# A mixture-of-experts trunk on one core: the first pair's tokens and the last pair's output through TensorE instead of through memory

## The diff under test

The first pair's tokens are no longer gathered: DVE builds a matrix `pick` of tokens by slots, with the norm's factor in it, and TensorE multiplies `h` by it (`first_tokens`). The last pair's output is no longer scattered: GpSimd builds a matrix of slots weighted for each token, TensorE turns it and multiplies the pair's output by it (`last_rows`), and DVE adds the result to `h` from the PSUM banks (`from_banks`). The rows of the other pairs are read back from `y_rows` when pair 14's scatter has landed (`from_memory`), with weights that are zero for rows of the last pair; `y_rows` is filled with zeros once at the start. Tokens of pair n+1 instead of n+2 are turned during pair n. ScalarE and DVE wait for GpSimd's matrix before the loop. The overflow path is moved ahead of the last pair, and the splitting of the gate weights behind it. The load of pair 2's weights no longer waits for gathers.

```diff
-    back = [cut(XT - 2 * (3 - b) * D, 2, D) for b in range(3)]
+    back = [cut(at, 2, D) for at in (LATENT + DC * D, ARENA, ARENA + 2 * D, ARENA)]
...
+                if L == 0:
+                    sp.wait_ge(const_ready.sem, 1)
+                    for k in range(2 * NT):
+                        sp.dma_start(y_rows[k * P:(k + 1) * P], zeros).then_inc(y_zeroed, 16)
...
-                for b in range(2):
-                    sp.wait_ge(x_got[b].sem, x_got[b].at(L, 16))
...
-                pg_v = io["w_pg"].rearrange("l (p c) n -> l p c n", c=DC)
-                for k in range(2):
-                    cols = slice(k * HALF, (k + 1) * HALF)
-                    sp.dma_start(w_g[:, :, cols], pg_v[L][:, :, cols]).then_inc(w_g_in[k].sem, 16)
-                sp.wait_ge(dn_done.sem, dn_done.at(L, PAIRS))
...
+                load_gates(0)
                 sp.wait_ge(x_over.sem, x_over.at(L, 1))
-                for t in range(NT):
-                    if t == NT - 1:
-                        sp.dma_start(emb[:, 0], emb_v[0]).then_inc(emb_in[0].sem, 16)
-                        sp.wait_ge(h_moe.sem, h_moe.at(L, 1))
-                    sp.dma_start(back[t % 3], y_rows.rearrange("(a t p) d -> t p a d", a=2, p=P)[t]).then_inc(back_in[t].sem, 16)
-
+                for b in range(2):
+                    sp.wait_ge(y_stored[b].sem, y_stored[b].at(L, 16 * (PAIRS // 2 - b)))
+                load_back(0)
+                load_back(1)
+                load_gates(1)
+                load_back(2)
+                sp.wait_ge(dn_done.sem, dn_done.at(L, PAIRS))
+                sp.dma_start(emb[:, 0], emb_v[0]).then_inc(emb_in[0].sem, 16)
+                sp.wait_ge(h_moe.sem, h_moe.at(L, 2))
+                load_back(3)
                 for t in range(1, NT):
                     sp.dma_start(emb[:, t], emb_v[t]).then_inc(emb_in[t].sem, 16)
...
-                for n in range(4):
+                for n in range(1, 3):
                     gather(n)
+
+                def do(ins):
+                    ins.then_inc(step.add(L), 1)
+                    step.wait(L)
+
+                pool.wait_ge(g_flip.sem, g_flip.at(L, 2))
+                alone(pool)
+                do(pool.tensor_tensor(last_c.rearrange("p (a t) e -> p a t e", a=2), chosen[:, :, :, NE - 2:NE],
+                                      top_w[:].unsqueeze(3).to_broadcast([P, 2, NT, 2]), ALU.mult))
+                pool.tensor_tensor(last_prod.rearrange("p a k s -> p (a k) s"), sel_rank.rearrange("p k (e s) -> p (k e) s", e=2),
+                                   last_c.rearrange("p k e -> p (k e)").unsqueeze(2).to_broadcast([P, 4 * NT, SLOT]), ALU.mult
+                                   ).then_inc(step.add(L), 1)
+                do(pool.tensor_tensor(kept, chosen[:, :, :, NE - 2], chosen[:, :, :, NE - 1], ALU.add))
+                do(pool.tensor_scalar(back_w, rank_f[:], float(SLOT), -1.0, ALU.is_lt, ALU.mult))
+                do(pool.tensor_tensor(kept, kept, back_w, ALU.mult))
+                do(pool.tensor_scalar(kept, kept, 1.0, None, ALU.add))
+                do(pool.tensor_tensor(back_w, kept, top_w[:], ALU.mult))
+                pool.wait_ge(slots_ready.sem, slots_ready.at(L, 1))
+                alone(pool)
+                pool.tensor_tensor(last_sel.rearrange("p t (e s) -> p (t e) s", e=2), last_prod[:, 0], last_prod[:, 1],
+                                   ALU.add).then_inc(last_ready.sem, 1)
+                if L == 0:
+                    pool.wait_ge(y_zeroed, 16 * 2 * NT)
...
-                for n in range(PAIRS):
-                    if n + 4 < PAIRS:
-                        gather(n + 4)
+                for n in range(PAIRS - 1):
+                    if n + 3 < PAIRS:
+                        gather(n + 3)
...
+                act.wait_ge(last_ready.sem, last_ready.at(L, 1))
+                alone(act)
+                with act.Fori(0, PAIRS // 2 - 1) as i:
...
+                pair(PAIRS - 1, 1)
+                for c in range(5):
+                    gate_high(0, c)
+                mean_square(2, 0, h_moe, 1)
+                for c in range(5, DC):
+                    gate_high(0, c)
+                ple_high(0)
+                mean_square(2, 1, h_moe, 2)
                 for c in range(DC):
                     gate_high(1, c)
-                mean_square(2, 0, h_moe, 1)
-                mean_square(2, 1, h_moe, 2)
-                ple_high(0)
                 mean_square(2, 2, h_moe, 3)
...
+                dve.tensor_tensor(weigh.rearrange("p (a t) e -> p a t e", a=2), chosen[:, :, :, 0:2], rstd[:, NT:2 * NT].unsqueeze(1).unsqueeze(3).to_broadcast([P, 2, NT, 2]),
+                                  ALU.mult).then_inc(step.add(L), 1)
...
+                do(dve.tensor_tensor(sel_prod.rearrange("p a k s -> p (a k) s"), sel_rank.rearrange("p k (e s) -> p (k e) s", e=2),
+                                     weigh.rearrange("p k e -> p (k e)").unsqueeze(2).to_broadcast([P, 4 * NT, SLOT]), ALU.mult))
+                dve.tensor_tensor(pick.rearrange("p t (e s) -> p (t e) s", e=2), sel_prod[:, 0], sel_prod[:, 1], ALU.add).then_inc(pick_ready.sem, 1)
...
+                dve.wait_ge(last_ready.sem, last_ready.at(L, 1))
+                alone(dve)
...
+                pair(PAIRS - 1, 1, False)
+
+                def from_memory(t):
                     dve.wait_ge(back_in[t].sem, back_in[t].at(L, 16))
-                    dve.scalar_tensor_tensor(h[:, t], back[t % 3][:, 0], top_w[:, 0, t:t + 1], h[:, t], ALU.mult,
-                                             ALU.add).then_inc(step.add(L), 1)
-                    step.wait(L)
-                    dve.scalar_tensor_tensor(h[:, t], back[t % 3][:, 1], top_w[:, 1, t:t + 1], h[:, t], ALU.mult,
-                                             ALU.add).then_inc(h_moe.sem, 1)
+                    for a in range(2):
+                        dve.scalar_tensor_tensor(h[:, t], back[t][:, a], back_w[:, a, t:t + 1], h[:, t], ALU.mult,
+                                                 ALU.add).then_inc(step.add(L), 1)
+                        step.wait(L)
+
+                def from_banks(t):
+
+                    dve.wait_ge(last_done.sem, last_done.at(L, t + 1))
+                    dve.tensor_tensor(h[:, t], h[:, t], ps2(2 * (t % 3) if t < 3 else 2, D), ALU.add).then_inc(h_moe.sem, 1)
...
+                from_memory(0)
+                from_banks(0)
+                for c in range(5):
+                    gate_low(0, c)
                 scaled(2, 0)
-                combine(1)
+                for c in range(5, DC):
+                    gate_low(0, c)
                 ple_split(0)
-                for c in range(5, DC):
+                from_memory(1)
+                from_banks(1)
+                for c in range(2):
                     gate_low(1, c)
                 scaled(2, 1)
-                combine(2)
+                for c in range(2, DC):
+                    gate_low(1, c)
+                from_memory(2)
+                from_banks(2)
+                ple_split(1)
                 scaled(2, 2)
-                combine(3)
-                ple_split(1)
+                from_memory(3)
+                from_banks(3)
                 scaled(2, 3)
...
+                def first_tokens():
+
+                    pe.wait_ge(pick_ready.sem, pick_ready.at(L, 1))
+                    for c in range(DC):
+                        for t in range(NT):
+                            last = pe.matmul(ps(c // 4, P, off=(c % 4) * P), h[:, t].rearrange("p (q c) -> p q c", c=DC)[:, :, c], pick[:, t],
+                                             start=(t == 0), stop=(t == NT - 1))
+                        if c % 4 == 3:
+                            last.then_inc(g_flip.sem, 1)
...
+                        tokens(n + 1, 1 - b)
...
+                first_tokens()
...
+                pe.wait_ge(last_ready.sem, last_ready.at(L, 1))
+                for t in range(NT):
+                    last = pe.transpose(ps(4, P, off=t * P), last_sel[:, t], ident[:])
+                last.then_inc(last_flip.sem, 1)
+                pair(PAIRS - 1, (PAIRS - 1) // RING, (PAIRS - 1) % 6, False, True)
+                pe.wait_ge(y_act.sem, y_act.at(L, PAIRS))
+                pe.wait_ge(y_dve.sem, y_dve.at(L, PAIRS))
+                pe.wait_ge(last_turned.sem, last_turned.at(L, 1))
+
+                def last_rows(t, b):
+
+                    for half in range(2):
+                        last = pe.matmul(ps(b + half), last_T[:, t], y_out[1][:, half * HALF:(half + 1) * HALF], start=True, stop=True)
+                    last.then_inc(last_done.sem, 1)
+
+                for t in range(NT - 1):
+                    last_rows(t, 2 * t)
                 turn_tile(2, 0, 0)
...
+                    if k == 0:
+                        pe.wait_ge(h_moe.sem, h_moe.at(L, 2))
+                        last_rows(NT - 1, 2)
                     if k % 2 == 0 and t < NT - 1:
-                        if t:
```

(91 more changed lines are left out.)

103 lines of the change are left out of this document (53 added, 50 removed).

## The computation

```python
def hier_moe(x, w_rg, b_rg, w_re, b_re, w_gate, w_up, w_down):
    ...
    combine = jnp.sum(jax.nn.one_hot(expert_id, N_EXPERTS, dtype=jnp.float32) * top_w[..., None], axis=1)
    y = jnp.zeros_like(tf)
    for e in range(N_EXPERTS):
        hid = jax.nn.silu(t @ w_gate[e]) * (t @ w_up[e])
        y = y + combine[:, e:e + 1] * (hid @ w_down[e]).astype(jnp.float32)
...
    for i in range(DEPTH):
        ...
        h = h + mixed @ w_out[i]
        h = h + hier_moe(rmsnorm(h, g_moe[i]), ...)
        gate = jax.nn.sigmoid((rmsnorm(h, g_ple[i]) @ w_pg[i]).astype(jnp.float32))
        h = h + (gate * (p[i] @ w_pe[i]).astype(jnp.float32)).astype(h.dtype)
    return rmsnorm(h, g_final)
```

## The kernel as it stood

| what | value |
| --- | --- |
| time, median of 3 | 1343.86 us (1342.4 to 1344.16) |
| the profiled execution | 1348.19 us, span 1346.2 us |
| PE busy | 1135.2 us (84%) |
| DVE busy | 508.8 us (38%) |
| ACT busy | 375.3 us (28%) |
| POOL busy | 207.6 us (15%) |
| share of the chain that ended last | PE 58%; DMA 20%; DVE 11%; ACT 6% |
| DMA engines, first four of 40 slices | 8210 (tenths) |

### Its profile

One profiled execution on the slowest core, in us unless ns is written; L12 is line 12 of the kernel. 1 busy time (PEld: TensorE's weight loads), 2 busy tenths in 40 slices (PEclk: granted clock), 3 DMA queues, 4 the chain that ended last, 5 costly groups with the idle time before them and its releaser, 6 DMA issues.

```text
span 1346.2 us, 14614 instructions
## 1 busy us (share of the span) xinstructions
PE 1135.2 (84%) x5620; PEld 668.2 (50%) x5620; DVE 508.8 (38%) x1013; ACT 375.3 (28%) x809; POOL 207.6 (15%) x273
## 2 busy tenths in 40 slices
PE   6999888999699887764999989799988988878386
PEld 5887555555333222313878865465543333322165
DVE  6335635433522111126543553473343121111453
ACT  5235545401111101124332454461020111111322
POOL 4004420101111111001120242201011111000001
PEclk9999998999799989996999998999998998889688
DMA  8210004222999999976041100135069999999702
GB/s 256 83 67 1 1 1 172 114 105 100 360 419 419 420 422 420 419 296 250 1 152 60 67 1 1 39 134 204 31 261 373 418 420 420 422 420 409 295 10 78
DMA packets 70189, 287.49 MB, mean 214 GB/s; under 512 B 17264, under 2 KB 18288, under 8 KB 46320
## 3 DMA queue, kind: packets, MB, share of 16 engines
q1 hardware_dynamic: 60912, 269.87, 50.0%
q0 software_dynamic: 9216, 16.80, 3.3%
HBM read 276.15 MB, written 27.26 MB: 225 GB/s over the span
## 4 chain that ended last, share of the span: by engine, by line
PE 58%; DMA 20%; DVE 11%; ACT 6%; SPq 3%; issue 2%; POOL 0%; POOLq 0%; DVEq 0%; ACTq 0%
PE bank L1866 10%; DMA low<-in_w_up 9%; PE bank L1790 8%; DMA high<-in_w_up 8%; PE bank L1618 6%; PE bank L1952 5%; PE bank L1594 4%; PE bank L1631 3%; PE bank L1883 3%; PE bank L1582 3%; PE bank L1642 3%; PE bank L1712 2%; PE bank L1704 2%; PE bank L1825 2%; ACT high L913 2%
## 5 line engine op out<-in xcount | busy, mean ns | idle before, releaser
L1373 DVE TENSOR_TENSOR high<-high,bank 128x256 f32<-128x256 f32 x32 | 19.3, 604 | 265.5 <-ACT high L952 265.5
L1790 PE MATMUL bank<-low,high 128*128 128x512 f32 x256 | 113.2, 595 | 0.0
L1866 PE MATMUL bank<-low,high 128*64 128x512 f32 x384 | 91.1, 629 | 12.8 <-DMA low<-in_w_up 12.8
L1883 PE MATMUL bank<-low,high 128*64 128x512 f32 x352 | 80.4, 598 | 12.0 <-ACT high L954 12.0
L1866 PE MATMUL bank<-low 128*64 128x512 f32 x320 | 76.3, 631 | 16.2 <-DMA low<-in_w_up 16.2
L952 ACT ACTIVATE high<-bank 128x256 f32<-128x256 f32 x32 | 12.3, 383 | 272.9 <-PE bank L1866 272.9
L649 POOL TENSOR_TENSOR low<-low 128x128 f32<-128x128 f32 (+3 forms) x64 | 65.5, 1043 | 137.7 <-DVE low L1200 137.7
L1790 PEld LDWEIGHTS bank<-low,high 128*128 128x128 f32 x256 | 47.4, 190 | 53.9 <-issue 53.9
L676 POOL DMA_INDIRECT low<-x_rows,tok_i x32 | 32.8, 1026 | 238.0 <-PE bank L1852 204.7
L698 POOL DMA_INDIRECT y_rows<-high,row_i x32 | 32.4, 1012 | 223.5 <-DVE high L1380 223.5
L1866 PEld LDWEIGHTS bank<-low,high 128*64 128x64 f32 x384 | 30.8, 145 | 71.5 <-issue 69.3
(11 more groups left out here) (260 smaller groups left out, 2254.9 us busy)
## 6 DMA issues: line engine op xcount, KB each, us to landing
low<-in_w_down SPq DMA_DIRECT2D x22, 2048.0 KB, 31.0
low<-in_w_gate SPq DMA_DIRECT2D x20, 2048.0 KB, 28.4
low<-in_w_up SPq DMA_DIRECT2D x20, 2048.0 KB, 32.9
high<-in_w_gate SPq DMA_DIRECT2D x10, 2048.0 KB, 28.4
high<-in_w_up SPq DMA_DIRECT2D x10, 2048.0 KB, 34.8
high<-in_w_down SPq DMA_DIRECT2D x10, 2048.0 KB, 35.4
low<-in_w_in SPq DMA_DIRECT2D x6, 2048.0 KB, 13.8
low<-in_w_out SPq DMA_DIRECT2D x2, 4096.0 KB, 12.7
```

Of the source, the lines that this page charges most:

```text
L1790: last = pe.matmul(ps(2 * (k % 2) + kind), oT[kind][:, m, t * P:(t + 1) * P], w_o[:, c, half * HALF:(half + 1) * HALF], start=(m == 0), st ...
L1866: last = pe.matmul(ps(2 + b, lo=SLOT * e, hi=SLOT * (e + 1)), xgT[b][:, c, SLOT * e:SLOT * (e + 1)], w_gu[2 * slot + e][:, :, c], start=(c ...
L1883: last = pe.matmul(ps(6 + half, lo=SLOT * e, hi=SLOT * (e + 1)), hidT[b][:, j, SLOT * e:SLOT * (e + 1)], w_dn[2 * slot + e][:, j, half * H ...
```

## On the chip

Change in run time: -0.76%.

The changed kernel takes 1335.3 us (median of 6, 1332.63 to 1338.39), the kernel before 1345.01 us (median of 6); the ratio is 0.9924, 95% interval [0.9909, 0.9938]. That is 9.7 us less, where 27 had been forecast. The profiled execution has a span of 1332.2 us, 14.0 less than the one before.

The account below looks back on a forecast made before the run. Bounds: the weight stream through most of the expert loop, a chain through memory at both ends. Two layers of 12.5 (tail) and 3.5 (head) give 32, less 5 for side costs: 1317 us, range 1308 to 1328.

Parts of the forecast that it names:

- two tails of 12.5: End of each layer's expert loop: the chain after the last pair gets 12 to 13 us shorter, counted as 12.5.
- two loop starts of 3.5: Start of each layer's expert loop: pair 2's weights no longer wait for gathers, worth 3 to 4 us a layer.
- 5 for side costs: Taken off the gain: 5 us for zeros written to y_rows, GpSimd's selection work ahead of the loop, and queueing of read-backs.
- The tail's mechanism: After the last pair: scatter, GpSimd's bookkeeping and read-back leave the chain; tile 0 stands at 601 instead of 613.
- The tail's size: Walk through DVE's operations in the tail: tile 1's split near 626, not 639.3, so 12 to 13 us a layer.
- The loop's start: Before pair 0: a 5.84 us gather gives way to DVE operations and products; first gate product from 360.12 to about 355.
- 32 products (7 to 8): Loop start on TensorE: the 32 products that replace the first gather take 7 to 8 us.
- The weight stream: Expert loop: the stream soon bounds it, so what counts is pair 2's earlier weights, worth 3 to 4 us.
- the hole: Loop start: 8 us in which the weight stream ran at only 219 GB/s; forecast to fill up.
- GpSimd's matrix ahead of the loop: Slower case, 1350 us, chance 0.04: ScalarE and DVE, waiting before pair 0, delay the loop over 10 us a layer; tail DVE-bound.
- The zeros: Kernel start: zeros written to y_rows, 4.2 MB beside the first weights; one of three costs sharing 5 us.

## Review

### Why the forecast of 1317 us had the direction and not the size

The change made the kernel 9.7 us faster (1345.01 to 1335.3 us), against 27 forecast: two tails of 12.5, two loop starts of 3.5, less 5 for side costs. The main cause of the gain is the tail: from the last pair's output copy to the end of the gate products it took 81.4 and 79.1 us in the two layers before and 72.9 and 70.3 after, so 17.3 us less. With pair 0's tokens gathered as before and only the last pair's part of the change and the lifted wait of the weight load kept, the kernel was no slower (1332.9 us), so the gain, as far as can be told, is the last pair's. The largest part of the shortfall is the expert loop: from routing to the last copy it took 262.3 and 263.0 us before and 265.9 and 265.9 after, so 6.5 us more, where 7 less were forecast, a swing of 13.5 us. (In a second trace with the same loop it took 265.1 and 262.9, a swing of 9.7; single traces differ by up to 3 us a layer here.) The tails' 17.3 instead of 25 are the next part, 7.7. The main cause in the loop is the price of the products that select pair 0's tokens, 15.5 us instead of 7 to 8; but with that alone mended the time hardly moved, because the way of pair 14's rows through memory then held the tail.

**The tail's mechanism: right.** The forecast said that the last scatter, GpSimd's bookkeeping and the read-back leave the chain, and that DVE adds tile 0 directly behind the last pair's copy. DVE's first add starts 0.01 us after the copy, and the first gate product 12.2 us after the copy began, before 26.6 and 26.1.

**The tail's size: too large.** The forecast walked through DVE's operations and had tile 1's gate products start about 30 us behind the copy. They start 33.2 behind it (before: 43.2 and 42.8). Such a walk leaves out DVE's waits: it is idle twice, 1.97 and 3.61 us, waiting for ScalarE. The first time ScalarE does a sum of squares ahead of the gate weights' high part, the second time a sum of squares, a table load of 1.28 us and a sigmoid ahead of the copy of tile 1 that DVE needs. The second wait was there before the change too and could be read from that trace:

```profile
638.00 1.29 DVE L1428 TENSOR_TENSOR x_lo<-bank,x_hi 128x512 fp32r<-128x512 f32 x2 [3.67 <-ACT x_hi L972]
```

With only that copy moved forward, the stretch from the first gate product to tile 1's shrank from 21.0 to 19.2 us. Another 1.5 us of layer 0's gain (0.8 of layer 1's) went behind that point: tile 1's first group took 8.10 us against 7.37, more of it at the lower of the two clocks (a mean grant of 0.71 from 631 to 640), and TensorE waited 0.51 us for the next layer's first tile.

**The loop's start: wrong, and the step that failed is "32 products (7 to 8)".** The forecast put 7 to 8 us for the 32 products that select pair 0's tokens, and from that the first gate-up product about 5 us earlier than before, near 355 us; it came at 360.67, against 360.12 before. The count of products was right; their time was 15.5 us. Each product reads every eighth word of the residual as TensorE's stationary operand. The trace has two weight loads for each, and these 64 took 15.35 us, 0.240 apiece, where 16 loads of neighbouring words just ahead took 1.86, 0.116 apiece. With the same products reading neighbouring words they took 7.38 us, which is the forecast's price, and pair 0's gate-up started 20.5 us after routing, not 28.6. (In that run the first pair's channels did not match its weights, so it is a measure of time alone; it took 1331.44 us, ratio 0.9899 [0.9868, 0.9930].) With pair 0's tokens gathered as before the kernel took 1332.9 us (ratio 0.9912 [0.9884, 0.9939]), not slower than the whole change (0.9924 [0.9909, 0.9938]): the products in place of the gather bring nothing that can be seen. The Trainium skill, page "SBUF — State Buffer", in the section "Door 1: The DMA port swizzle", says that on-chip memory is read in lines of 16 bytes and that accesses which each cross to a new line pay a penalty, free strides ending at 4 fp32 words. Here the stride is 8 fp32 words, 32 bytes, and the trace agrees in direction: 0.240 against 0.116 us.

**The weight stream: the hole closed, another opened, and the 3 to 4 us were too much.** The forecast gave the first gate-up product no weight of its own and counted the stream alone: pair 2's weights no longer wait for gathers, worth 3 to 4 us a layer. They were asked for at 351.77 instead of 355.32, and the stretch 352 to 360 rose from 219 to 367 GB/s. But the ring has three places, and the next is free only when pair 0's gate-up is done, which came no earlier (the refill was asked for at 367.95); from 367 to 373 the stream fell to 317 GB/s. With pair 0's gate-up 8 us earlier the stretch 367 to 373 ran at 421 GB/s. Even so the term did not come: with the selection products reading neighbouring words the last copy came 1.2 and 0.0 us sooner than in the kernel before, and with the gather kept 1.0 and 2.7 us, not 3 to 4.

**GpSimd's matrix ahead of the loop: named as a risk, real and small.** ScalarE was held until 369.61 and only then loaded its table, 1.28 us which had been hidden before (348.39, with 19.5 us of idle time behind it):

```profile
348.39 1.28 ACT L952 ACT_TABLE_LOAD   x1
369.19 0.38 ACT L952 ACTIVATE high<-bank 128x256 f32<-128x256 f32 x1 [19.52 <-PE bank L1866]
```

The first silu came 38.8 us after routing instead of 35.4. With the wait moved behind it the silu came at 35.7, and the time did not change measurably (1333.93 us). The Trainium skill, page "ScalarE: Activation LUTs", section "What ACT_TABLE_LOAD costs", gives 1283 ns for the load and about 1380 ns of drain for a switch; the trace has the 1.28, and no drain is seen here: the silu started 1.29 us after the load began, and in the tail the load began at 627.46, 0.01 us after the operation before it had ended, and the sigmoid 1.30 us later.

**The zeros: no cost seen.** Layer 0's routing began at 332.1 us, and between 331.5 and 332.9 in the six edited kernels, which write them too; before, it began at 333.8. The forecast took off 5 us for three side costs together. Of these the zeros cannot be seen, while GpSimd's matrix (above) and the read-backs (below) cost something, each in a way of its own.

**What the forecast did not name at all: pair 14 takes the place of pair 15.** Its scatter and read-back, 7.6 and 7.5 us one after the other, now run beside the last pair, whose copy comes about 13 us behind pair 14's. In the changed kernel the two ends meet within 0.1 us in layer 0. In every traced layer in which the loop ended over 1 us earlier, DVE waited for the read-back, 0.9 to 2.7 us: with neighbouring words in the selection products the last copy came 4.8 and 2.9 us sooner, and the first gate product 3.7 and 2.0 us later behind it. So from routing to the end of the gate products the faster start was worth only 1.2 and 0.6 us by itself. With neighbouring words, the wait for GpSimd's matrix put behind the first silu, ScalarE's copy moved forward and tile 0's read-back issued alone, all together (and the first pair's channels again not matching its weights), the kernel took 1326.34 us, ratio 0.9850 [0.9832, 0.9869]; the first gate product still started 14.0 and 15.8 us behind the copy. By the ratio that is some 20 us less than before, of the 27 forecast. That pair 14's way through memory holds most of the rest is argued from those starts; no run took that way out.

### What to carry to other kernels

When a gather is replaced by products, price the weight load by the layout it reads, not by the product's shape alone: look in the trace for loads of the same stride. When the last of a row of transfers is taken off the chain, the one ahead of it is next: compare its way with the time of one more step of the loop before counting a gain. And walk through every engine's order in a tail, not only that of the one that looks busiest, since ScalarE, busy for 28 per cent of the span before, held DVE for 5.6 us here.

### What the runs showed of the hardware that was not expected

- A weight load of 128 x 128 fp32 took 0.240 us with words 32 bytes apart (15.35 for 64) and 0.113 us (7.22 for 64) with neighbouring words. The slow ones kept their pace at either clock: 33 in 7.70 us at a mean grant of 0.78, 32 in 7.61 us at 1.00.
- A read of 1 MB from memory took 7.44 us with nothing asked for behind it and the DMA engines at 123 GB/s in its second half; in the kernel before, at an otherwise idle time and with two more asked for behind it, such a read took 4.78 us in layer 0 and 6.22 in layer 1. The reason is open.
- TensorE was granted half its clock (0.50, 1.2 GHz) from 606 to 624 us before, after it had stood idle from 596 on; after, from 598 to 610, with products in it, the grant was 0.96, and it fell to 0.52 from 610 to 616.
